# A bias row product of the spatial-gating branch: contraction height 3 against 128 on an eight-core decoder layer

**Trace summary.** How to read it: one execution, slowest core, us unless ns; L and a number is a source line. 1 busy time by engine, 2 the same in 40 slices (tenths; PEclk the granted TensorE clock), 3 DMA queues, 4 the chain that set the end, 5 groups by cost and what they waited for, 6 DMA issues and landing times.

```text
span 1941.3 us, 28446 instructions; the slowest of 8 cores (1927.4 to 1941.3 us)
## 1 busy us (share of the span) xinstructions
PE 1731.1 (89%) x10284; PEld 869.6 (45%) x10464; DVE 923.5 (48%) x1878; ACT 653.3 (34%) x1029; POOL 220.1 (11%) x208
## 2 busy tenths in 40 slices
PE   0788788987887998997899899999999999999997
PEld 0445344444443444444444444444444444444443
DVE  1146375645547675654572523426244261533515
ACT  0345346666643546655511111111111111111110
POOL 2113011111111111121121000001000010000001
PEclk9999899999999999998899999999999999999999
DMA  9996512101111211039199311202012030110201
GB/s 161 197 168 73 102 45 78 54 23 66 66 53 57 79 53 70 30 86 144 33 173 205 100 44 36 95 12 87 33 55 76 12 119 1 66 65 13 97 1 65
DMA packets 89052, 145.21 MB, mean 75 GB/s; under 512 B 22099, under 2 KB 59219, under 8 KB 88918
## 3 DMA queue, kind: packets, MB, share of 16 engines
q1 hardware_dynamic: 31670, 106.16, 15.7%
q0 software_dynamic: 57248, 37.23, 15.3%
HBM read 147.04 MB, written 33.55 MB: 93 GB/s over the span
## 4 chain that ended last, share of the span: by engine, by line
PE 69%; DVE 11%; DMA 7%; ACT 6%; issue 6%; POOL 2%; DVEq 0%; ACTq 0%; POOLq 0%; SPq 0%
PE bank L660 15%; PE pair L641 14%; PE pair L646 14%; PE bank L561 4%; PE pair L464 4%; ACT P L777 3%; PE pair L539 3%; PE bank L464 2%; PE pair L507 2%; DMA wd_sb<-w_down 2%; PE bank L507 2%; DMA kT<-ada_w 2%; DVE small L935 1%; DMA w_in_sb<-w_in 1%; DVE xbuf L930 1%
## 5 line engine op out<-in xcount | busy, mean ns | idle before, releaser
L777 ACT ACTIVATE P<-pair 128x1024 bf16<-128x1024 f32 (+1 forms) x320 | 284.9, 899 | 228.8 <-PE pair L544 136.2
L641 PE MATMUL pair<-h2T,wg_sb 128*128 128x512 bf16 x1382 | 329.8, 379 | 1.8 <-issue 0.5
L646 PE MATMUL pair<-h2T,wu_sb 128*128 128x512 bf16 x1377 | 329.7, 379 | 1.6
L1125 DVE TENSOR_TENSOR gT<-pair,sg 128x512 bf16<-128x512 f32 x176 | 120.9, 690 | 422.2 <-PE pair L646 422.2
L660 PE MATMUL bank<-wd_sb,gT 128*128 128x512 bf16 x1376 | 306.3, 381 | 6.6 <-DMA wd_sb<-w_down 4.8
L845 ACT ACTIVATE sg<-pair 128x512 f32<-128x512 f32 x176 | 105.1, 597 | 561.8 <-PE pair L641 561.8
L660 PEld LDWEIGHTS bank<-wd_sb,gT 128*128 128x128 bf16 x1408 | 138.1, 98 | 166.8 <-issue 8.3
L646 PEld LDWEIGHTS pair<-h2T,wu_sb 128*128 128x128 bf16 x1408 | 137.8, 98 | 166.1
L641 PEld LDWEIGHTS pair<-h2T,wg_sb 128*128 128x128 bf16 x1408 | 137.6, 98 | 166.1 <-issue 0.4
L561 PE MATMUL bank<-V,P 128*128 128x129 bf16 x2176 | 186.4, 228 | 2.3 <-ACT P L777 1.8
L464 PE MATMUL pair<-w_in_sb,hT 128*128 128x512 bf16 x643 | 161.9, 387 | 25.1 <-DVE rtmp L972 15.8
(11 more groups left out here) (160 smaller groups left out, 1763.7 us busy)
## 6 DMA issues: line engine op xcount, KB each, us to landing
xbuf<-x SPq DMA_DIRECT2D x64, 512.0 KB, 7.0
y<-xbuf SPq DMA_DIRECT2D x32, 512.0 KB, 2.7
xt<-y SPq DMA_DIRECT2D x32, 512.0 KB, 4.7
xr<-y SPq DMA_DIRECT2D x32, 512.0 KB, 3.5
y<-xr SPq DMA_DIRECT2D x32, 512.0 KB, 2.6
wg_sb<-w_gate POOLq DMA_DIRECT2D x11, 512.0 KB, 20.7
wu_sb<-w_up POOLq DMA_DIRECT2D x11, 512.0 KB, 23.1
wd_sb<-w_down POOLq DMA_DIRECT2D x11, 512.0 KB, 33.0
```

What stands on the lines that cost most here:

```text
L641: mm = pe.matmul(banks[bg][:, :], wg[f // 2][:, kc, (f % 2) * 128:(f % 2 + 1) * 128], h2T[:, kc, :], start=(kc == 0), stop=(kc == 7))
L646: mm = pe.matmul(banks[bu][:, :], wu[f // 2][:, kc, (f % 2) * 128:(f % 2 + 1) * 128], h2T[:, kc, :], start=(kc == 0), stop=(kc == 7))
L777: a = act.activation(out=Pt[n % 3][:, :, q0:512], in_=pairs[pair_of(gb, kt)][:, :, q0:512], func=AF.Exp, scale=0.125)
L1125: i = v.tensor_tensor(out=gT[:, f, :], in0=banks[2 * (f % 2) + 1][:, :], in1=sg[f % 2][:], op=ALU.mult)
```

**Old kernel.**

| | us |
|---|---|
| median of three runs | 1951.86 |
| lowest, highest | 1947.48, 1952.54 |
| profiled execution, span of its slowest core | 1941.3 |
| spans of the eight cores in it | 1927.4 to 1941.3 |
| TensorE (PE) busy | 1731.1 (89%) |
| VectorE (DVE) busy | 923.5 (48%) |
| ScalarE (ACT) busy | 653.3 (34%) |
| GpSimd (POOL) busy | 220.1 (11%) |

**Task.**

```python
def _spatial_gating(z, ln_g, ln_b, w_s, b_s):
    B, S, _ = z.shape
    u, v = z[..., :SGU_WIDTH], z[..., SGU_WIDTH:]
    v = _layernorm(v, ln_g, ln_b)
    v = v.reshape(B, S // CHUNK, CHUNK, SGU_GROUPS, SGU_GROUP_DIM)
    causal = jnp.tril(jnp.ones((CHUNK, CHUNK), dtype=bool))
    w = jnp.where(causal[None], w_s, jnp.zeros_like(w_s))
    sv = jnp.einsum('gts,bnsgc->bntgc', w, v) + b_s.T[None, None, :, :, None]
    return u * sv.reshape(B, S, SGU_WIDTH)
...
# x (16, 2048, 1024) float32, 4 groups, chunks of 128; width 512
```

**Change tried.** The buffer of the bias has 128 rows in place of 3. GpSimd clears all of it at the start, ahead of its first load (`load_ada(0)`, the first 512 columns of the conditioning weights), and the DMA of the bias row waits for that. VectorE fills the first three rows as before. Each of the 32 bias matmuls contracts over all 128 rows: ones in both the old and the new rows of the stationary side, zeros in the 125 new rows of the moving side. The cleared buffer is 128 x 512 in 32-bit elements; the matmul reads its first half, as bf16.

```diff
--- before.py
+++ after.py
@@ -112,7 +112,7 @@
     sglg = sA("sglg", [128, 512], F32)
     sglb = sA("sglb", [128, 512], F32)
     WT = sA("WT", [128, 4, 128], BF16)
-    sgub = sA("sgub", [3, 512], F32)
+    sgub = sA("sgub", [128, 512], F32)
     sgub3 = sgub[:].bitcast(BF16)[:, 0:512]
     uT = sA("uT", [128, 4, 512], BF16)
 
@@ -482,7 +482,7 @@
                 pe.wait_ge(sem("WT"), at("WT", 3))
                 pe.wait_ge(sem("sgub"), at("sgub"))
 
-            pe.matmul(bank[:, :], ones_b[0:3, :], sgub3, start=True, stop=False)
+            pe.matmul(bank[:, :], ones_b[:], sgub3, start=True, stop=False)
             for q in range(4):
                 mm = pe.matmul(bank[:, q * 128:(q + 1) * 128], vln4[tt][:, q * 128:(q + 1) * 128], WT[:, q, :],
                                start=False, stop=(q == 3))
@@ -862,7 +862,7 @@
             up(v.tensor_tensor(out=WT[:, g, :], in0=WTf[:, g, :], in1=tri_f[:], op=ALU.mult), "WT", g)
 
         part = [Pt[1][0:3, 0, :], Pt[1][0:3, 1, :], qT2[0][0:3, 0, :]]
-        rest = [sgub[:], ytmp[0:3, 0:512], ytmp[0:3, 512:1024]]
+        rest = [sgub[0:3, :], ytmp[0:3, 0:512], ytmp[0:3, 512:1024]]
         for k in range(3):
             i = v.tensor_copy(out=part[k], in_=rest[k])
             if k > 0:
@@ -878,7 +878,7 @@
         up(v.scalar_tensor_tensor(out=acc[1], in0=part[1], scalar=ident_f[0:3, 1:2], in1=acc[0], op0=ALU.mult, op1=ALU.add),
            "sgpart", "acc1")
         v.wait_ge(sem("sgpart"), at("sgpart", "acc1"))
-        up(v.scalar_tensor_tensor(out=sgub3, in0=part[2], scalar=ident_f[0:3, 2:3], in1=acc[1], op0=ALU.mult, op1=ALU.add), "sgub")
+        up(v.scalar_tensor_tensor(out=sgub3[0:3, :], in0=part[2], scalar=ident_f[0:3, 2:3], in1=acc[1], op0=ALU.mult, op1=ALU.add), "sgub")
         up(v.tensor_scalar(out=gsrow[:], in0=gsrow[:], scalar1=1.0 - LAM_INIT, scalar2=None, op0=ALU.mult), "lam", "gs")
         v.tensor_tensor(out=lamt[:, 0:64], in0=lam4[:, 0:64], in1=lam4[:, 64:128], op=ALU.mult)
         up(v.tensor_tensor(out=lamt[:, 64:128], in0=lam4[:, 128:192], in1=lam4[:, 192:256], op=ALU.mult), "lam", "prod")
@@ -1190,6 +1190,7 @@
                                       in_=adaw_d[:, j * 512:(j + 1) * 512].rearrange("(h a p) n -> a p h n", p=128, a=2)[a]),
                        "ada1", jj, 16)
 
+        up(pool.memset(sgub[:], 0.0), "sgzero")
         load_ada(0)
         load_ada(1)
         up(pool.memset(V[:, 0:8, :, 128:130], 1.0), "vone", 0)
@@ -1301,7 +1302,8 @@
         for dst, src in ((cos_t[:], cos_d[:, :]), (sin_t[:], sin_d[:, :]), (adabT[:], adabT_d[:, :]),
                          (sglg[:], sglg_d[0:1, :].partition_broadcast(128)), (sglb[:], sglb_d[0:1, :].partition_broadcast(128))):
             up(sp.dma_start(out=dst, in_=src), "param", None, 16)
-        up(sp.dma_start(out=sgub[:], in_=sgb_d[0:1, :].partition_broadcast(3)), "param", None, 16)
+        sp.wait_ge(sem("sgzero"), at("sgzero"))
+        up(sp.dma_start(out=sgub[0:3, :], in_=sgb_d[0:1, :].partition_broadcast(3)), "param", None, 16)
         up(sp.dma_start(out=WTf, in_=sgwT_d.rearrange("g s t -> s g t")), "param", None, 16)
         up(sp.dma_start(out=lam4, in_=lam_d[0:1, :].partition_broadcast(128)), "param", None, 16)
         up(sp.dma_start(out=gsrow[:], in_=subg_d[0:1, :].partition_broadcast(128)), "param", "gs", 16)
```

**After the run.** The edit hardly moved the run time (-0.28%).

| | before | changed |
|---|---|---|
| median of 17 runs, us | 1949.18 | 1944.66 |
| lowest, us | 1945.27 | 1939.86 |
| profiled execution, slowest core, us | 1941.3 | 1943.8 |

The ratio of changed to before is 0.9972, with a 95% interval of 0.9962 to 0.9982: by 0.0028 of 1949 us, 5.5 us faster, 3.5 to 7.4 us. In some runs of every kernel the cores of a die show a lower granted clock and the run is longer for it; the ratio leaves them out, the medians do not.

The account below looks back on a forecast made before the run. TensorE was taken to set the pace in the attention stage. Of 6.4 us saved there 4.8 us was kept, less 0.5 us for the clear: net gain 4.3 us, forecast 1947.5 us, range 1942 to 1953 us.

Parts of the forecast that it names:

- The reading of the gaps: At the attention stage's bias matmuls, each change of row count drains TensorE about 0.10 us; full height avoids both changes.
- The sum on TensorE: Over the 32 bias matmuls of the attention stage, two changes of 0.10 us each save 6.4 us on TensorE.
- The part that reaches the end: Of the 6.4 us saved in the attention stage, a factor of 0.75, an estimate, was kept: 4.8 us.
- that step: In the attention stage, saving is lost shortly ahead of waits for the exponentials, TensorE's largest, 57.2 us of 860.
- forecast gain of 4.3 us: Whole kernel: 4.8 us kept from the attention stage, against 0.5 us more for the clear at the start.
- The start: The clear of 128 by 512 on POOL, ahead of the first conditioning load, was estimated to cost 0.5 us more.
- The way to the other side: Attention stage: 128 live rows lower the granted clock; another 0.01 over 860 us costs about 8 us, giving 1956 us.

**Why the prediction was right, and which of its terms were off.**

**The main cause.** The kernel became 5.5 us faster (3.5 to 7.4 us) because a matmul over 3 rows between matmuls over 128 rows costs TensorE 0.096 us ahead of it and 0.101 us behind it beyond its columns, and a matmul over 128 rows does not. The traces have it in the distances from start to start: from an input matmul of 512 columns to the bias matmul, from a value matmul of 129 columns to it, and from it to the mixing matmul behind it. With the clear and the DMA's wait kept and only the matmul put back to 3 rows, they were 0.312, 0.153 and 0.317 us as before, and the kernel took 1.0008 (0.9994 to 1.0023) of the time before; with the full height they are 0.216, 0.057 and 0.216 us and it takes 0.9972 (0.9962 to 0.9982). The clear is in both, so it is not the source of the gain.

**The reading of the gaps held.** The prediction took each change of row count as about 0.10 us and a full-height bias matmul as free of both. The traces have 0.096 and 0.101 us. Where the bias matmul was cut in four and set between the mixing matmuls, eight changes for each product in place of two, the form over 3 rows took 1955.8 us and that over 128 rows 1939.5 us (runs with an even clock on both dies; the kernel before has 1944.4 us by such runs). And 176 extra matmuls of zeros in the feed-forward, where TensorE has no slack, were 36.8 us dearer over 3 rows than over 128, against 34.7 us by the gaps.

**What makes the gap is narrower than "a change of row count".** The bias over 65 rows, 62 of them zeros, had gaps of 0.216, 0.057 and 0.220 us, those of 128 rows. So the counts need not be equal; 65 and 128 rows behave as one setting of the array, and 3 and 64 rows each as another than 128. The Trainium skill, TensorEngine Tiling (Array Packing), section Tiling Modes, has settings of 128, 64 and 32 rows, and changing from one to another, not merely from one tile to another, drains TensorE. The trace agrees, and puts 0.096 to 0.106 us on it each way. That a plain matmul over 3 or 64 rows runs in one of the shorter settings is a reading of these gaps. Part of that may be the weight load, which is then no longer hidden. Three bias matmuls of a core follow a wait with nothing to hide their load. They start 0.03 us after it, over 3 rows as over 128; one in the changed kernel, where the granted clock is 0.58 from 965.3 to 966.0 us and the matmul takes 0.58 us in place of 0.38:

```profile
965.34 0.10 PEld L485 LDWEIGHTS bank<-sgub,ones_b 128*128 128x128 bf16 x1 [1.87 <-issue]
965.37 0.58 PE L485 MATMUL bank<-sgub,ones_b 128*128 128x512 bf16 x1 [1.72 <-DVE catA L1049]
```

That the rest, some 0.07 us, is the emptying of the array is a reading and was not tested apart.

**The sum on TensorE was 6.0 us, not 6.4.** Of a core's 32 bias matmuls, 29 have a matmul directly ahead and three a wait: 29 times 0.096 and 32 times 0.101 us is 6.0 us. The prediction, 32 times two changes of 0.10 us, allowed for the three in its factor and not in its sum. TensorE's busy time from the first to the last bias matmul, mean of the cores, bears the sum out: 721.1 us before and 723.4 us with the 3-row matmul put back, against 716.5 us in the changed kernel, 717.2 us over 65 rows and 716.1 us with the full-height bias matmul cut in four, 5.7 us less in the mean.

**The part that reaches the end.** The prediction kept 0.75 of the sum as an estimate. The time gives 5.5 of 6.0 us, 0.9, but with an interval of 3.5 to 7.4 us it could be 0.6 or all. The traces speak for less. From the first to the last bias matmul, mean of the eight cores, TensorE's waits of over 0.15 us with a named releaser add up to 113.2 us before and 113.1 us with the 3-row matmul put back, but to 117.0 us in the changed kernel, 117.4 us over 65 rows and 117.4 us with the full-height bias matmul cut in four. So about 4 us of the 6.0 came back as waits, mostly for VectorE: the wait for the rotation went from 23.7 to 26.7 us, that for the exponentials only from 56.3 to 56.8 us. The prediction named the exponentials as what would take it back, and that step was wrong.

The stretch itself is 840.5 us before and 842.6 us with the 3-row matmul put back, and 839.0, 840.0 and 838.8 us in the changed kernel, over 65 rows and with the full-height bias matmul cut in four, 2.3 us less in the mean. Between the two kernels with the bias matmul cut in four, over 3 and over 128 rows, 16.3 of 25.9 us reached the end, 0.63. Between this ledger, 2 to 4 us, and the middle of the timing, 5.5 us, a difference stays open; only the lower end of the interval meets it. So the forecast gain of 4.3 us is borne out as to its size by the timing, and its factor of 0.75 was an estimate for which the traces give less.

**The forecast time.** The forecast of 1947.5 us was the median of three runs, 1951.86 us, less the gain. Over 17 runs the kernel before has 1949.18 us, 2.7 us lower, and that is nearly all of the 2.8 us by which the measured 1944.66 us lies below the forecast.

**The start was mis-sized.** The forecast charged 0.5 us for the clear ahead of the first load. The clear took 0.53 us, but in a hole of GpSimd's time: the load was issued 0.03 us later, at 1.59 for 1.56 us. The kernel with the clear alone, 1.6 us above the one before with an interval of 1.2 us below it to 4.5 us above, shows no cost either.

**The way to the other side did not open.** The prediction's strongest way to a slower kernel had the full height lower the granted clock. The clock of the stretch from 200 us is 0.91 in both kernels. Over 120 to 980 us it is 0.94 to 0.96 on the eight cores before and 0.94 to 0.96 after. The mean of the cores from the first to the last bias matmul is 0.956 before, 0.952 with the 3-row matmul put back, 0.951 in the changed kernel and 0.952 over 65 rows, so two executions over 3 rows differ by as much. With the 176 extra matmuls in the feed-forward the cores had a mean clock of 0.973 to 0.976 over 3 rows and 0.973 to 0.977 over 128. The 125 rows of zeros, or of live activations against zeros, cost no clock that shows here.

**What to carry to other kernels.**

Look for a short matmul (few contraction rows, such as a bias or a row of ones) among full ones, and read from the timeline the distance of its start from its neighbours' and whether its weights are loaded ahead of it. Busy time does not show it, as the gap is counted as busy. If the distance is 0.1 us more than the columns need, on both sides, padding the contraction with zeros to more than 64 rows (65 and 128 were tried) removes both gaps at no cost in columns, provided that the padding is really zeroed once, in time that nobody waits for. What this is worth is the number of changes times 0.1 us where TensorE never waits, and clearly less where it runs into the next engine: in this attention stage TensorE's waits grew by about 4 us of the 6.0 that it saved.

**What the runs showed of the hardware.**

- A change between 3 or 64 rows and 128 rows costs TensorE 0.096 to 0.106 us each way, with the same columns before and after, at 129 and at 512 columns ahead of it alike; 65 against 128 rows cost 0.004 us at most.
- A weight load of 3 rows takes 90 ns and one of 65 or 128 rows 97 to 98 ns. The Trainium skill, TensorE: Matmul & The Clock Gate, section LDWEIGHTS (loading the stationary operand), has the time go by columns and not by contraction rows; the trace agrees to within those 8 ns, so the row count changes what a load can hide behind, not how long it is.
- 128 extra columns in a matmul of their own are not dearer than as part of a longer one: with the full-height bias matmul cut in four pieces of 128 columns, 96 more matmuls and weight loads in all, the pieces step at 0.056 us and the kernel is as fast as the changed one, 0.9972 of the time before.
